# Band attention started 21 rounds behind the recurrence, its projections cut into twelve steps

**Profiler page.** One profiled execution on the slowest core, in us unless ns is written; L12 is line 12 of the kernel. 1 busy time (PEld: TensorE's weight loads), 2 busy tenths in 40 slices (PEclk: granted clock), 3 DMA queues, 4 the chain that ended last, 5 costly groups with the idle time before them and its releaser, 6 DMA issues.

```text
span 4253.5 us, 59373 instructions
## 1 busy us (share of the span) xinstructions
PE 4032.8 (95%) x26080; PEld 3219.3 (76%) x26080; DVE 1755.0 (41%) x2888; ACT 1318.5 (31%) x2313; POOL 1177.3 (28%) x613
## 2 busy tenths in 40 slices
PE   8899999999999999999999989999988999999998
PEld 4757676766998997676667767697877988888887
DVE  2545454533240248762105572232187332323353
ACT  3232323222232244562113352122275212122133
POOL 1102010112114357661222101243102523333353
PEclk9999999999999999999999999999998999999999
DMA  3101010003011121100111001120100211111111
GB/s 89 32 2 31 2 31 2 16 16 111 31 41 50 40 80 40 35 21 30 35 45 50 30 1 43 47 92 20 50 1 21 70 50 50 50 50 41 49 50 40
DMA packets 164978, 168.68 MB, mean 40 GB/s; under 512 B 8176, under 2 KB 152432, under 8 KB 164720
## 3 DMA queue, kind: packets, MB, share of 16 engines
q1 hardware_dynamic: 164720, 164.89, 12.2%
HBM read 156.48 MB, written 8.39 MB: 39 GB/s over the span
## 4 chain that ended last, share of the span: by engine, by line
PE 78%; DVE 12%; ACT 4%; POOL 3%; issue 3%; DMA 0%; POOLq 0%; SPq 0%; DVEq 0%; ACTq 0%
PE bank L627 15%; PE bank L629 15%; PE bank L628 15%; PE bank L592 9%; PE bank L615 3%; PE bank L1104 3%; PE bank L603 2%; PE bank L1119 1%; PE bank L582 1%; PE bank L777 1%; PE bank L1270 1%; POOL H L3422 1%; PE bank L769 1%; PE bank L1294 1%; PE bank L895 1%
## 5 line engine op out<-in xcount | busy, mean ns | idle before, releaser
L627 PE MATMUL bank<-XT_r,W_r 128*128 128x512 f32 x1744 | 700.8, 402 | 8.4 <-ACT BIG L1969 1.9
L628 PE MATMUL bank<-BIG_r,W_r 128*128 128x512 f32 x1624 | 632.5, 389 | 0.0
L3364 POOL TENSOR_TENSOR W_r<-W,W_r 128x2048 fp32r<-128x2048 f32 (+1 forms) x74 | 309.2, 4179 | 760.4 <-ACT W_r L1432 760.4
L629 PE MATMUL bank<-XT_r,W_r 128*128 128x512 f32 x1232 | 481.1, 390 | 0.0
L627 PE MATMUL bank<-W_r,BIG_r 128*128 128x256 f32 (+1 forms) x1280 | 418.0, 327 | 1.4 <-DVE MIX_r L2705 0.4
L592 PE MATMUL bank<-XT,W 128*128 128x512 f32 x928 | 405.5, 596 | 3.2 <-POOL MIX L3237 2.2
L627 PEld LDWEIGHTS bank<-XT_r,W_r 128*128 128x128 f32 x1744 | 328.2, 188 | 88.6 <-issue 14.2
L629 PE MATMUL bank<-W_r,BIG_r 128*128 128x256 f32 (+1 forms) x1152 | 380.4, 330 | 0.0
L628 PEld LDWEIGHTS bank<-BIG_r,W_r 128*128 128x128 f32 x1624 | 305.3, 188 | 71.9 <-issue 10.3
L592 PEld LDWEIGHTS bank<-XT,W 128*128 128x128 f32 x928 | 175.1, 191 | 220.1 <-issue 218.6
L629 PE MATMUL bank<-W_r,MIX_r 128*128 128x256 f32 x960 | 272.1, 283 | 0.0
(11 more groups left out here) (427 smaller groups left out, 7803.6 us busy)
## 6 DMA issues: line engine op xcount, KB each, us to landing
W<-w_in SPq DMA_DIRECT2D x29, 1024.0 KB, 5.5
W<-w_in_e SPq DMA_DIRECT2D x33, 512.0 KB, 6.4
MIX<-w_up SPq DMA_DIRECT2D x15, 1024.0 KB, 5.3
MIX<-w_down SPq DMA_DIRECT2D x15, 1024.0 KB, 4.9
W<-w_in_o SPq DMA_DIRECT2D x12, 1024.0 KB, 5.1
W<-w_in SPq DMA_DIRECT2D x17, 512.0 KB, 4.1
H<-x SPq DMA_DIRECT2D x16, 512.0 KB, 9.5
W<-w_out SPq DMA_DIRECT2D x7, 1024.0 KB, 5.1
```

The lines of the kernel that those rows point to most:

```text
L627: E.matmul(b[:, 0:n], lh, rh, start=k == ks[0], stop=False)
L628: E.matmul(b[:, 0:n], lh, rl, start=False, stop=False)
L629: mm = E.matmul(b[:, 0:n], ll, rh, start=False, stop=k == ks[-1])
L3364: G.tensor_tensor(WLO[k % 2][:, 0:n], WSTAGE[k % 2][:, 0:n], WHI[k % 2][:, 0:n], ALU.subtract).then_inc(*s_split.mark("split", k))
```

**Timings so far.**

| | before |
|---|---|
| time, median of 3 (us) | 4251.11 |
| lowest to highest (us) | 4241.97 to 4251.35 |
| the profiled execution: its time, its span (us) | 4255.23, 4253.5 |
| PE busy (us, share) | 4032.8 (95%) |
| PEld / DVE / ACT / POOL busy (us) | 3219.3 / 1755.0 / 1318.5 / 1177.3 |
| chain that ended last | PE 78%, DVE 12%, ACT 4%, POOL 3%, issue 3% |

**Reference program.**

```python
def even_layer(h, g, w_in, ...):
    p = rmsnorm(h, g) @ w_in
    p_shift = token_shift(p[..., :SHIFT_WIDTH], shift_mu)
    p_r, p_k, p_v, p_wd, p_ad = jnp.split(p_shift, [...], axis=-1)
    gate_a, q_b, k_b, v_b, gate_b = jnp.split(p[..., SHIFT_WIDTH:], [...], axis=-1)
    y_a = rwkv7_mix(p_r, p_k, p_v, p_wd, p_ad, ...) * jax.nn.silu(gate_a)
    y_b = chunk_attention(q_b, k_b, v_b, att_bias) * jax.nn.silu(gate_b)
    return h + jnp.concatenate([y_a, y_b], axis=-1) @ w_out

# rwkv7_mix, for each token:
    def step(state, inp):
        r_t, w_t, k_t, v_t, a_t, b_t = inp
        sa = jnp.einsum('bhvk,bhk->bhv', state, a_t)
        state = (state * w_t[:, :, None, :] + sa[..., None] * b_t[:, :, None, :]
                 + v_t[..., None] * k_t[:, :, None, :])
        return state, jnp.einsum('bhvk,bhk->bhv', state, r_t)

# chunk_attention, for each chunk of queries and its band of keys:
        s = jnp.einsum('bhqd,bhkd->bhqk', q_blk, kb) * scale + bias
        s = jnp.where(valid, s, NEG_INF)
        p = jax.nn.softmax(s, axis=-1)
        return jnp.einsum('bhqk,bhkd->bhqd', p, vb)
```

**Change tried.**

`pace` gets a lead: the recurrence takes 21 rounds alone, and the band then takes its steps from round 21 on, 60 for each 56 rounds. The band's projections are 12 steps for a block (each q or k half in two steps of four products, the v tiles two to a step). After the recurrence's last round the band goes on alone. The gate products, which came after all tiles, are woven with the last two tiles of the last block. The tile code moves into functions of its own, one for each engine, with the same instructions; GpSimd's gets waits on its own earlier work around the mask. The diff, cut to its core:

```diff
         yield
 
 
-def pace(main, other, steps, rounds):
-
-    for r in range(rounds):
+def pace(main, other, steps, rounds, lead=0):
+
+    for r in range(-lead, rounds):
         a = next(main, "end")
-        b = next(other, "end") if (r + 1) * steps // rounds > r * steps // rounds else None
+        b = next(other, "end") if r >= 0 and (r + 1) * steps // rounds > r * steps // rounds else None
         if a == b == "end":
             return
         yield
@@ -270,7 +270,7 @@
                 self.pe, self.act = signal(f"{name}_pe"), signal(f"{name}_act")
                 self.dve, self.pool = signal(f"{name}_dve"), signal(f"{name}_pool")
 
-        RW_ROUNDS, BAND_STEPS = 224, 224
+        RW_ROUNDS, BAND_STEPS, BAND_LEAD = 56, 60, 21
         pe, dve, act, pool, sp = (Program() for _ in range(5))
         E = V = S = G = Y = Dry()
         counting = True
@@ -418,6 +418,12 @@
         OUT_ORDER = ([(n, t) for n in range(2) for t in range(NT)] + [(2, t) for t in range(4)] +
                      [(2 + j, t + 4 - 4 * j) for t in range(4) for j in range(2)] + [(3, t) for t in range(4, NT)])
         EVEN_OUT, ODD_V, ODD_GATE, ODD_OUT = 0, 4, 8, 16
+
+        def band_tiles(c, tile, gates):
+            for i in range(NT - 2 if c == 3 else NT):
+                yield from tile(c, i)
+            if c == 3:
+                yield from weave(chain(tile(c, NT - 2), tile(c, NT - 1)), chain(nothing(4), gates))
 
         def out_order(st):
             if st is not odd:
@@ -853,50 +859,62 @@
 
         def pe_band():
             after(pe, begin)
+            gates = pe_gate_T(band, for_band, "gate", lambda ct: (gate_slot(ct % 3), 0, done("band", "w_gate", ct // 3)))
             for c in range(4):
                 for g, what in ((0, "q"), (1, "k")):
-                    yield from pe_product_T(band, for_band, (what, c), w_band, XT, KD, g * P, done("band", "w", c))
+                    for half in range(2):
+                        b, hs = for_band.open("band", what, c, half), slice(half * HALF, (half + 1) * HALF)
+                        pe.wait_ge(*for_band.free("band", what, c, half))
+                        pe.wait_ge(*done("band", "w", c))
+                        for k in range(KD):
+                            mm = E.matmul(b[:, :], w_band[:, k, g * P:(g + 1) * P], XT[:, k, hs], start=k == 0,
+                                          stop=k == KD - 1)
+                            if k == 3:
+                                yield
+                        mm.then_inc(*band.pe.mark("band", what, c, half))
+                        yield
                 for t in range(NT):
                     pe_product_N(band, for_band, ("v", c, t), w_band, XT, KD, t, P, 2 * P, done("band", "w", c))
-                    if t % 4 == 3:
+                    if t % 2:
                         yield
                 band.pe.note("band", "w_free", c)
-                for i in range(NT):
...
-                    yield from nothing(4)
+                yield from band_tiles(c, pe_band_tile, gates)
+
...
         def tensor_program():
             follow(range(NT), pe_rms_tile(begin))
             begin.pe.note("end", "begin", "pe")
-            run(pace(pe_rwkv(), pe_band(), BAND_STEPS, RW_ROUNDS))
+            run(pace(pe_rwkv(), pe_band(), 4 * BAND_STEPS, 4 * RW_ROUNDS, BAND_LEAD))
             rw.pe.note("end", "rwkv", "pe")
...
 
         def act_band():
             after(act, begin)
+            gates = act_gate_T(band, for_band, "gate", ACT.Silu)
             for c in range(4):
                 for what, dst, scale in (("q", QT_B, 0.125), ("k", KT_B, 1.0)):
                     for half in range(2):
+                        yield
                         if c and half == 0:
                             act.wait_ge(*done("band", "o", c - 1, NT - 1))
                         act_copy_out(band, for_band, (what, c, half), dst[:, half * HALF:(half + 1) * HALF], HALF,
...
                 for t in range(NT):
                     if t % 2 == 0:
                         act_copy_out(band, for_band, ("v", c, t), VN_B[:, t, :], P)
-                    if t % 4 == 3:
+                    if t % 2:
                         yield
                 band.act.note("band", "qkv_act", c)
...
+                yield from band_tiles(c, act_band_tile, gates)
...
         def dve_band():
             after(dve, begin)
             for c in range(4):
-                yield from nothing(4)
-                for t in range(NT):
-                    if t % 2:
-                        dve_copy_out(band, for_band, ("v", c, t), VN_B[:, t, :], P)
-                    if t % 4 == 3:
-                        yield
+                yield from nothing(8)
+                for t in range(1, NT, 2):
+                    dve_copy_out(band, for_band, ("v", c, t), VN_B[:, t, :], P)
+                    yield
                 band.dve.note("band", "qkv_dve", c)
...
+                yield from band_tiles(c, dve_band_tile, nothing(8))
...
             pool.wait_ge(*band.pool.last())
             for half in range(2):
                 band.pool.note("gtmp_free", "band", "gate", half)
+            gates = pool_gate_T(band, "gate", lambda ct, half: half_of(MIX[:, 4 + ct, :], half),
+                                lambda ct, half: done("ev", "band", "o", *((2, NT - 2) if ct < 3 else (3, 4 * half + 2))))
             for c in range(4):
-                yield from nothing(6)
-                for i in range(NT):
-                    if band_keys(i)[1] == 3:
-                        for hl in range(2):
-                            pool.wait_ge(*done("ev", "band", "far", c, i, hl))
-                            G.memset(S_B[hl][64:128, 0:64], NEG).then_inc(*band.pool.mark("band", "masked", c, i, hl))
-                    yield from nothing(6)
-            yield from pool_gate_T(band, "gate", lambda ct, half: half_of(MIX[:, 4 + ct, :], half),
-                                   lambda ct, half: done("ev", "band", "o", 3, NT - 2))
+                yield from nothing(12)
+                yield from band_tiles(c, pool_band_tile, gates)
+
+        def pool_band_tile(c, i):
+            if band_keys(i)[1] == 3:
+                pool.wait_ge(*rw.pool.last())
+                pool.wait_ge(*band.pool.last())
+                for hl in range(2):
+                    pool.wait_ge(*done("ev", "band", "far", c, i, hl))
+                    G.memset(S_B[hl][64:128, 0:64], NEG).then_inc(*band.pool.mark("band", "masked", c, i, hl))
+                pool.wait_ge(*band.pool.last())
+            yield from nothing(6)
```

More of the change, by code:

```diff
@@ L859, in pe_band @@
                 for t in range(NT):
                     pe_product_N(band, for_band, ("v", c, t), w_band, XT, KD, t, P, 2 * P, done("band", "w", c))
-                    if t % 4 == 3:
+                    if t % 2:
                         yield
                 band.pe.note("band", "w_free", c)
-                for i in range(NT):
[L865 to L869, removed]
-                            for hl in range(2):
[L871 to L877, removed]
-                    yield from nothing(4)
-                    for hl in range(2):
[L880 to L884, removed]
-                    yield
-                    b = for_band.open("band", "o", c, i)
-                    pe.wait_ge(*for_band.free("band", "o", c, i))
-                    for hl in range(2):
[L889 to L898, removed]
@@ L899, in pe_band, with pe_band_tile @@
-            yield from pe_gate_T(band, for_band, "gate", lambda ct: (gate_slot(ct % 3), 0, done("band", "w_gate", ct // 3)))
+                yield from band_tiles(c, pe_band_tile, gates)
+        def pe_band_tile(c, i):
+            near, far, nk, k0 = band_keys(i)
+            pe.wait_ge(*done("band", "qkv_act", c))
+            pe.wait_ge(*done("band", "qkv_dve", c))
+            for what, n, at in (("far", far, k0), ("near", near, k0 + far)):
+                if n:
+                    for hl in range(2):
+                        b = for_band.open("band", what, c, i, hl)
+                        pe.wait_ge(*for_band.free("band", what, c, i, hl))
+                    for hl in range(2):
+                        pr = slice(64 * hl, 64 * hl + 64)
+                        E.matmul(for_band.bank("band", what, c, i, hl)[:, 0:n * P], QT_B[pr, i * P:(i + 1) * P],
+                                 KT_B[pr, at * P:(at + n) * P], start=True, stop=True).then_inc(
+                                     *band.pe.mark("band", what, c, i, hl))
+            yield from nothing(4)
+            for hl in range(2):
+                pe_transposes(band, for_band, ("p_tr", c, i, hl),
+                              [S_B[hl][:, j * P:(j + 1) * P] for j in range(min(4, nk))],
+                              done("band", "unit", c, i, hl))
+            if nk > 4:
+                pe_transposes(band, for_band, ("p_last", c, i), [S_B[hl][:, HALF:HALF + P] for hl in range(2)])
+            yield
+            b = for_band.open("band", "o", c, i)
```

(106 more changed lines are left out.)

**Estimate beforehand.** It took TensorE, nearly full, as the bound, with 105 us of idle and slow clock to win. Net 7 us a block, 28 us for four, with 5 us back: 4251 - 28 + 5 = 4228 us, range 4195 to 4262.

**Effect.** The kernel now needs 0.55% more time.

| | before | after |
|---|---|---|
| time, median (us) | 4250.85 (4 runs) | 4268.33 (4 runs) |
| lowest to highest (us) | 4241.97 to 4251.35 | 4265.89 to 4275.47 |
| ratio to before, 95% interval | | 1.0055 [1.0043, 1.0067] |
| span of the profiled execution (us) | 4253.5 | 4268.5 |

The account below looks back on a forecast made before the run.

Parts of the forecast that it names:

- the last chunk steps: Chunk steps of a channel block's second half, 657 to 700 us; moving tiles over five key blocks out gains 4 us a block.
- That TensorE bounds the stage and only idle and slow clock can be won: From 125 to 925 us TensorE is busy 735.0 of 800.0 us; 65 us idle and at most 40 us clock loss are winnable.
- The gain inside the recurrence: Expected per block: 6 us from the middle stretch, 3 us from the factors, 4 us from the last chunk steps.
- the middle stretches: Chunk steps beside the second group's factors, where the band's projections go; expected gain 6 us a block.
- the first factors: Inverse factors of a channel block's first group, 585 to 614 us, 5.4 us idle; expected gain 3 us a block.
- The stops in the preparation stretch: Tile steps mixed into preparation, where VectorE is busy 16.2 of 23 us, stop TensorE about 6 us a block.
- the price of the unpaired rounds: First 21 rounds without band tiles, last 21 without recurrence, partly covered by gate products: 5 us back.
- The full stretch: Projection stretch, 488 to 562 us, said to have no idle time; the band's projections, 42.4 us a block, leave it.

**Why the prediction was wrong.**

**The cause of the outcome is the lead of 21 rounds.** With the lead set to 0 and all else of the change kept, the kernel took 4237.0 us instead of 4268.3 us; with the band's projections in six steps instead of twelve the pair was 4238.3 and 4269.3 us; with the band paced to end with the recurrence it was 4229.2 and 4269.4 us. That is 31, 31 and 40 us for the lead. The twelve-step cut is worth 1 us, which is within the scatter. The rest of the change gains 6 us (4238.3 against 4244.75 us of the kernel before, measured beside it; by the interval 2 to 10 us). Which part of the rest it is was not separated. In the traces idle time differs between those two only from the last chunk steps on, where the gate products are woven with the last two tiles (20.2 against 22.5 us).

**That TensorE bounds the stage and only idle and slow clock can be won** was right. Slow clock is counted here as the time that it adds while TensorE works. The layer, from 40 us to the output projection, is 990.3 us before and 1005.6 us after. Before, it has 67.7 us of idle, 40.9 us of slow clock and 881.7 us of work at full clock; the changed kernel has 82.1, 41.1 and 882.3 us. In all eight kernels measured this work is 881 to 885 us, and the same 234 records of dummy products (28 us) are in it. So the 15.3 us between the two are nearly all idle time (14.5 us).

**The gain inside the recurrence** came out in its sum and not in its terms. The prediction gave 24 us to the middle stretches (first group's chunk steps beside the second group's factors), 12 us to the first factors and 16 us to the last chunk steps, 52 us for four blocks. Measured as idle and slow clock together, the middle stretches went from 23.5 to 5.1 us, the first factors from 24.6 to 23.5 us and the last chunk steps from 47.1 to 19.2 us, 47 us in all. The middle stretch holds the projections now and TensorE waits 0.6 us there in the third block (57.36 of 58.00 us busy, clock 1.00), where it had waited 3.4 us. That the sum is near is in part luck: the factors gave 1 us and not 12, and the share of the chunk steps is not clean. In the last block the projections stood beside them, and the tiles were left for the tail.

**The stops in the preparation stretch** were seen and sized well: the prediction gave 6 us a block, 24 us; idle and slow clock grew there from 9.0 to 29.6 us, 20.6 us. The band's projections were work that TensorE could do without asking VectorE for anything, while the chain of the preparation ran on VectorE, ScalarE and GpSimd. Tiles in their place do ask VectorE, in order. In the preparation of a later block the changed kernel has VectorE busy 39.62 of 61.50 us and TensorE idle for 2.3 us at a clock of 0.94, where the kernel before was idle for 1.3 us at full clock.

**The step that failed is the price of the unpaired rounds**: the prediction gave 5 us back for the first 21 rounds without band and the last ones without recurrence together. As a whole the lead cost 31 to 40 us. From the recurrence's end to the first gate product the changed kernel takes 60.3 us, in which TensorE is busy 33.1 us at a clock of 0.56. That is 27.2 us idle and 15.3 us of slow clock while it works, 42.5 us. In the first block's preparation, with no band beside it, another 11.2 us are idle and slow clock against 4.3 us before. Two things were missed. First, the number of steps: `pace` tests whether its quotient rose and then takes one step, so 60 steps do not fit into 54 rounds. The band falls 6 rounds behind in each block, and 45 steps are left where the prediction had 21. Second, the cost of a tile alone: 11.5 to 12 us for one over five key blocks, of which TensorE waits 4.21 us for the softmax, whose last link is VectorE's scaling, and works 7 us at half clock. At full clock beside the recurrence the same 10 transposes took 1.31 us instead of 2.37 us.

**What the long tail suggests is still not the whole cause.** With the pacing mended only two tiles stood alone, and with the band paced to end with the recurrence none did; both kernels took 4269 to 4270 us, as the changed one. The steps taken out of the tail went into the recurrence and lengthened it by as much: its end moved from 862.8 to 890.7 us when 21 of them came back. Nor is being behind at the end the cause: with no lead and the drift kept, 24 steps were left and the kernel took 4237.0 us, and with the lead and no drift 21 were left and it took 4269.3 us. In each of the four kernels with the lead it was paid in some stage.

The clearest part is at the start. Between the two kernels without a tail, the first 21 rounds took 105.5 us with the lead and 132.2 us without. That is 26.7 us less for 41.9 us less of TensorE work; the other 15 us came back as idle time (14.9 against 4.9 us) and slow clock (5.1 against 0 us). Of the 14.9 us, 10.5 us are waits that VectorE ended, 3.6 us ScalarE and 0.8 us GpSimd. A further 14 us are in the preparation of the later blocks, where with the lead the projections no longer all stand (8.9 us idle and 5.1 us slow clock, against 0.0 us). In the rest of the layer the lead costs 12 us more in the last chunk steps and gains 12 us in the middle stretches. Over the whole layer, TensorE's wait before the tiles' transposes is 20.0 us with the lead and 2.7 us without, which is 17 of the 20.5 us of idle time between the two.

In the tail of the changed kernel the mean granted clock is 0.56. It fell to the lower level, 1.2 GHz, at 866.5 us, inside the first long wait for VectorE, and stood there for nearly all of the tail, while the 10 transposes took 2.37 us; in the gate products behind it the grant is 0.99:

```profile
866.50:904.00 37.50, 21.21 (x112) 15.14 (x114) 11.59 (x30) 12.87 (x32) 0.29 (x2) 0.50 0.00 1
907.40:924.50 17.10, 10.79 (x50) 8.07 (x51) 5.42 (x12) 7.01 (x14) 0.29 (x2) 0.50 0.00 1
```

The trace agrees with the Trainium skill's page "TensorE: Matmul & The Clock Gate", section "What's actually happening", by which the array runs at 1.2 or 2.4 GHz depending on how busy it has lately been. The section "HAM oscillation — how this bites in real kernels" of that page in the Trainium skill tells of a loop that is back at the slow clock after each wait for data from a DMA. The tail is like it in that the waits bring the slow clock, with VectorE in the place of the DMA, and unlike it in that the clock did not change at each wait but stayed low through several tiles.

**What stays open.** Four kernels have the lead, with tails of seven tiles, two, one to two, and none, and all end within 2 us of each other. That is shown only as a balance of stages, not explained: no run moved the first block's projections back to the start and kept the rest of the lead, and none tried a shorter lead. The stage figures come from one profiled execution of each kernel, and those differ from the medians by up to 7 us.

**What to carry to other kernels.**

Here two streams that share engines in fixed order did best when they started and ended together (4229.2 us, against 4244.5 us for the kernel before). A lead leaves one stream unpaired at the front and the other at the back, and here the waits for VectorE, ScalarE and GpSimd come to light in those rounds, so the work moved out of them does not shorten them by its length (26.7 us for 41.9 us of TensorE work). The full stretch was not a stretch with too much work: its independent products were what hid a chain, so before moving filler out of a stretch, estimate how long the stretch would be without it. And count the steps that a pacing rule really takes, for both streams, before trusting the ratio in its arguments: a rule that takes at most one step a round left 24 steps over.

**What the runs showed of the hardware.**

The size of one effect was unexpected: a dependent tile with nothing beside it holds TensorE 11.5 to 12 us for work that takes about 4 us at full clock (1.31, 1.31 and 1.35 us for transposes, output and next scores in the kernel with the mended pacing), 4.21 us of it a single wait for the softmax, ended by VectorE's scaling, and the work itself at half clock, 2.37 us for the same 10 transposes.
